# A hybrid decoder trunk on one core: the first FFN's input without its root, turned inside the neighbouring blocks

## What was changed

For the first FFN only, the input that is turned is x times the norm's weights, without the division by the root (scaled). Token block 0 is turned in the middle of token block 1's part of the last GLU block, and token block 1 in the middle of token block 0's part of the first FFN block; the 44 filler transposes and the separate place of the transposes are gone. The squares are summed into scratch in PSUM after the last gate, and one root and one inverse serve both token blocks. The inverse root of each token is applied in the FFN's hidden layer, as the scale of the gate's silu and as a scalar factor on the up half, in all eleven blocks. The second norm keeps its old form.

```diff
--- before.py
+++ after.py
@@ -956,9 +956,6 @@
                         for c in range(TC):
                             gate_of(c)
                     split_hi(act_e, Before, 4 * n + p + PART_SLOTS)
-            act_e.wait_ge(part_used, 4 * GLU_BLOCKS)
-            gate_of(1)
-
             def split_block_end(first_part):
 
                 for p in (2, 3):
@@ -966,22 +963,29 @@
 
             n_hT = [0]
 
-            def round_hT():
-
-                base = 2 * TC * n_hT[0]
-                for c in range(TC):
+            def round_hT(tokens=range(TC)):
+
+                for c in tokens:
                     for k in range(2):
-                        act_e.wait_ge(hT_ps, base + 2 * c + k + 1)
+                        n_hT[0] += 1
+                        act_e.wait_ge(hT_ps, n_hT[0])
                         activation(hT_hi[:, 4 * k:4 * k + 4, c * P:(c + 1) * P],
                                    bank(4 * c + k).rearrange("p (dc t) -> p dc t", dc=4), ACT.Copy).then_inc(hi_sides, 1)
-                n_hT[0] += 1
+
+            def sum_of_squares(c):
+
+                act_e.wait_ge(glu_add, TC * GLU_BLOCKS - 1 + c)
+                activation(bank(2 + 4 * c, 2), x_res[:, c, :], ACT.Square, accum_out=small[:, 8 + c:9 + c]).then_inc(sq_done, 1)
+                n_squares[0] += 1
 
             def gates_of(j):
                 for p in range(w_part(j), w_part(j) + 4):
                     if p == w_part(j) + 3:
                         act_e.wait_ge(part_used, Ffn.parts(p + 1))
                         for c in range(TC):
-                            activation(gate[:, c, :], bank(c)[:, 0:FH], ACT.Silu).then_inc(silu_done, 1)
+                            act_e.wait_ge(rms_inv, 2)
+                            activation(gate[:, c, :], bank(c)[:, 0:FH], ACT.Silu, scale=small[:, 8 + c:9 + c]
+                                       ).then_inc(silu_done, 1)
                     split_hi(act_e, Ffn, p + PART_SLOTS)
 
             def turned(j):
@@ -1002,9 +1006,14 @@
                     else:
                         finish()
 
+            round_hT((0,))
+            act_e.wait_ge(part_used, 4 * GLU_BLOCKS)
+            gate_of(1)
             for c in range(TC):
-                square(c, glu_add, TC * GLU_BLOCKS - 1 + c)
-            round_hT()
+                sum_of_squares(c)
+            round_hT((1,))
+            act_e.wait_ge(sq_done, CH + n_squares[0])
+            root(small[:, 8:8 + TC], D)
             split_block_end(2 * FIRST_FFN)
             gates_of(0)
             turned(0)
@@ -1439,6 +1448,15 @@
                 invert(small[:, 8 + c:9 + c])
                 stt(xn[:, c, :], x_res[:, c, :], small[:, 8 + c:9 + c], gain[:, :], mul, mul).then_inc(xn_ready, 1)
 
+
+
+            def scaled(c):
+
+                dve.wait_ge(gain_in, 16)
+                dve.wait_ge(glu_add, TC * GLU_BLOCKS - 1 + c)
+                n_norm[0] += 1
+                tt(xn[:, c, :], x_res[:, c, :], gain[:, :], mul).then_inc(xn_ready, 1)
+
             for n in range(GLU_BLOCKS):
                 last = n == GLU_BLOCKS - 1
 
@@ -1450,15 +1468,12 @@
 
                 if last:
                     gated(0)
+                    scaled(0)
                 for p in range(2 if last else 4):
                     if p == 3:
                         for c in range(TC):
                             gated(c)
                     split_lo(dve, Before, 4 * n + p + PART_SLOTS)
-            gated(1)
-            for c in range(TC):
-                normalise(c)
-
             def split_block_end(first_part):
 
                 for p in (2, 3):
@@ -1477,7 +1492,8 @@
                     if p == w_part(j) + 3:
                         for c in range(TC):
                             dve.wait_ge(silu_done, TC * j + c + 1)
-                            tt(act[:, c, :], gate[:, c, :], bank(c)[:, FH:2 * FH], mul).then_inc(act_ready, 1)
+                            stt(act[:, c, :], bank(c)[:, FH:2 * FH], small[:, 8 + c:9 + c], gate[:, c, :], mul, mul
+                                ).then_inc(act_ready, 1)
                     split_lo(dve, Ffn, p + PART_SLOTS)
 
             def turned(j):
@@ -1499,15 +1515,19 @@
                     else:
                         finish()
 
-            def lo_hT():
-
-                for c in range(TC):
+            def lo_hT(tokens=range(TC)):
+
+                for c in tokens:
                     for half in range(2):
                         lo_of_side(hT_lo[:, 4 * half:4 * half + 4, c * P:(c + 1) * P],
                                    bank(4 * c + half).rearrange("p (dc t) -> p dc t", dc=4),
                                    hT_hi[:, 4 * half:4 * half + 4, c * P:(c + 1) * P])
 
-            lo_hT()
+            lo_hT((0,))
+            gated(1)
+            scaled(1)
+            lo_hT((1,))
+            invert(small[:, 8:8 + TC])
             split_block_end(2 * FIRST_FFN)
 
             def lambda_products(j):
@@ -2065,7 +2085,7 @@
                                            dc == 0, dc == DC - 1)
                     ins.then_inc(part_used, 1)
 
-            def by_tokens(at, p0, outs, side, sides=None, early=False):
+            def by_tokens(at, p0, outs, side, sides=None, early=False, turned_at=None):
 
 
                 parts = [None] * 4
@@ -2083,6 +2103,15 @@
                             ins.then_inc(part_used, 1)
                         elif early and p == 3:
                             ins.then_inc(block_done, 1)
+                        if (c, p) == turned_at:
+                            turn_tokens(0, 1 - c)
+
+            def turn_tokens(k, c):
+                pe.wait_ge(xn_ready, TC * k + c + 1)
+                for dc in range(DC):
+                    ins = transpose(bank(4 * c, 2)[:, dc * P:(dc + 1) * P], xn[:, c, dc * P:(dc + 1) * P])
+                    if dc % 4 == 3:
+                        ins.then_inc(hT_ps, 1)
 
             def hT_block(dc, c):
                 return both(hT, every, dc, slice(c * P, (c + 1) * P))
@@ -2111,20 +2140,12 @@
                 if n < GLU_BLOCKS - 1:
                     token_blocks(Before, 4 * n, outs, hT_block)
                 else:
-                    by_tokens(Before, 4 * n, outs, hT_block, early=True)
-
-            n_norm = [0]
-
-            def norm_transposes(early, between, b=2):
-                k = n_norm[0]
+                    by_tokens(Before, 4 * n, outs, hT_block, early=True, turned_at=(1, 1))
+
+            def norm_transposes(k, early, between, b=2):
                 for c in range(TC):
                     keep_running((early, between)[c], b)
-                    pe.wait_ge(xn_ready, TC * k + c + 1)
-                    for dc in range(DC):
-                        ins = transpose(bank(4 * c, 2)[:, dc * P:(dc + 1) * P], xn[:, c, dc * P:(dc + 1) * P])
-                        if dc % 4 == 3:
-                            ins.then_inc(hT_ps, 1)
-                n_norm[0] += 1
+                    turn_tokens(k, c)
 
             def gate_up(j, side):
                 token_blocks(Ffn, w_part(j), [bank(c) for c in range(TC)], side)
@@ -2174,12 +2195,11 @@
                         ins.then_inc(part_used, 1)
                     turn(j)
 
-            norm_transposes(44, 0)
-            by_tokens(Ffn, w_part(0), [bank(c) for c in range(TC)], hT_block, sides=2 * ROUNDS)
+            by_tokens(Ffn, w_part(0), [bank(c) for c in range(TC)], hT_block, sides=2 * ROUNDS, turned_at=(0, 1))
             keep_running(18, 6)
             turn(0)
             mixer_pass(hT_block)
-            norm_transposes(15, 27)
+            norm_transposes(1, 15, 27)
 
             def score_products(h):
                 if h % 2 == 0:
```

## What the kernel has to compute

```python
def rms_norm(x, g):
    xf = x.astype(jnp.float32)
    y = xf * lax.rsqrt(jnp.mean(xf * xf, axis=-1, keepdims=True) + RMS_EPS)
    return (y * g.astype(jnp.float32)).astype(x.dtype)

def swiglu(h, w_gate_up, w_down):
    g, u = jnp.split(h @ w_gate_up, 2, axis=-1)
    return (jax.nn.silu(g) * u) @ w_down

# layer 0
h = rms_norm(x, norm_mix_g[0])
y = s5_mixer(h, ...)
a, g = jnp.split(jax.nn.gelu(y) @ ssm_w_glu[0], 2, axis=-1)
x = x + a * jax.nn.sigmoid(g)
h = rms_norm(x, norm_ffn_g[0])
x = x + swiglu(h, ffn_w_gate_up[0], ffn_w_down[0])      # D_FF = 2816
# layer 1: differential attention, then top-2-of-8 expert SwiGLU, then the final norm
```

## Baseline

| what | us |
| --- | --- |
| median of 3 runs | 1280.37 (1279.89 to 1280.47) |
| profiled execution | 1280.67 |
| its span in the trace | 1278.9 |
| TensorE matmuls busy | 1231.2 (96%) |
| VectorE busy | 1018.3 (80%) |
| ScalarE busy | 868.7 (68%) |
| mean granted TensorE clock | 0.988 |

### One profiled run, no edit

The page is one execution under the profiler, slowest core; times in us unless marked ns, Lnnn a source line. Parts: engine busy times, 40 slices in busy tenths (PEclk is TensorE's granted clock), DMA queues, the critical chain, the costliest instruction groups (busy, mean ns, idle before and its releaser), DMA issues.

```text
span 1278.9 us, 20006 instructions
## 1 busy us (share of the span) xinstructions
PE 1231.2 (96%) x6805; PEld 1056.3 (83%) x6805; DVE 1018.3 (80%) x1265; ACT 868.7 (68%) x1074; POOL 75.4 (6%) x84
## 2 busy tenths in 40 slices
PE   3899999999999899999999999999999999999996
PEld 2788888888898788898898898898898898898895
DVE  7975555555557756998998999999999999999995
ACT  8735544444555745777877877877878778778784
POOL 4825000000000000000000000000000000000000
PEclk8899999999999989999999999999999999999999
DMA  7159965565192047999999999999999999999960
GB/s 133 35 144 344 366 196 179 187 197 165 40 323 67 1 150 235 402 391 383 319 395 379 320 391 372 326 393 370 332 389 378 326 386 379 327 379 378 333 234 36
DMA packets 135001, 354.24 MB, mean 277 GB/s; under 512 B 23584, under 2 KB 64736, under 8 KB 123488
## 3 DMA queue, kind: packets, MB, share of 16 engines
q1 hardware_dynamic: 133504, 348.25, 76.1%
q0 software_dynamic: 1440, 5.24, 1.1%
HBM read 347.42 MB, written 3.67 MB: 275 GB/s over the span
## 4 chain that ended last, share of the span: by engine, by line
PE 87%; DVE 8%; ACT 3%; issue 1%; DMA 0%; DVEq 0%; SPq 0%; ACTq 0%
PE ps L2047 26%; PE ps L2049 26%; PE ps L2048 26%; PE ps L1863 5%; ACT hi L477 1%; DVE xin L1395 1%; DVE bp L1400 1%; DVE bp L1366 1%; DVE bp L1365 1%; DVE lo L483 1%; PE ps L1992 1%; PE ps L2384 1%; PE ps L2385 1%; ACT gain L805 0%; ACT L805 0%
## 5 line engine op out<-in xcount | busy, mean ns | idle before, releaser
L483 DVE TENSOR_TENSOR lo<-raw,hi 128x1024 fp32r<-128x1024 f32 (+1 forms) x668 | 756.4, 1169 | 171.4 <-ACT hi L477 153.1
L477 ACT ACTIVATE hi<-raw 128x1024 fp32r<-128x1024 f32 (+1 forms) x674 | 673.7, 1019 | 265.0 <-PE ps L2049 264.1
L2047 PE MATMUL ps<-hi,xeT_hi 128*128 128x512 f32 (+1 forms) x768 | 288.5, 376 | 0.4 <-issue 0.4
L2049 PE MATMUL ps<-hi,xeT_lo 128*128 128x512 f32 (+1 forms) x768 | 285.2, 371 | 0.0
L2048 PE MATMUL ps<-lo,xeT_hi 128*128 128x512 f32 (+1 forms) x768 | 285.1, 371 | 0.0
L2047 PEld LDWEIGHTS ps<-hi,xeT_hi 128*128 128x128 f32 x768 | 144.5, 188 | 20.2 <-issue 0.6
L2049 PEld LDWEIGHTS ps<-hi,xeT_lo 128*128 128x128 f32 x768 | 144.2, 188 | 20.2
L2048 PEld LDWEIGHTS ps<-lo,xeT_hi 128*128 128x128 f32 x768 | 144.3, 188 | 19.6
L2047 PE MATMUL ps<-hi,turned_hi 128*128 128x512 f32 x352 | 137.7, 391 | 0.1
L2049 PE MATMUL ps<-hi,turned_lo 128*128 128x512 f32 x352 | 137.5, 391 | 0.0
L2048 PE MATMUL ps<-lo,turned_hi 128*128 128x512 f32 x352 | 137.1, 389 | 0.0
(11 more groups left out here) (320 smaller groups left out, 1278.1 us busy)
## 6 DMA issues: line engine op xcount, KB each, us to landing
raw<-in_moe_w_gate_up_dram SPq DMA_DIRECT2D x256, 512.0 KB, 6.1
raw<-in_moe_w_down_dram SPq DMA_DIRECT2D x88, 1024.0 KB, 7.3
raw<-in_moe_w_gate_up_dram SPq DMA_DIRECT2D x128, 384.0 KB, 4.0
raw<-in_ffn_w_gate_up_dram SPq DMA_DIRECT2D x44, 512.0 KB, 5.6
raw<-in_attn_w_qkv_dram SPq DMA_DIRECT2D x24, 512.0 KB, 4.7
raw<-in_ffn_w_down_dram SPq DMA_DIRECT2D x22, 512.0 KB, 4.5
raw<-in_ssm_w_glu_dram SPq DMA_DIRECT2D x16, 512.0 KB, 6.4
raw<-in_attn_w_o_dram SPq DMA_DIRECT2D x8, 512.0 KB, 10.0
```

The lines of the kernel that those rows point to most:

```text
L477: nc.scalar.activation(hi[at.slot(p)][:, 0:at.width(p)], raw[r][:, cols], ACT.Copy).then_inc(hi_ready, 1)
L483: dve.tensor_tensor(lo[at.slot(p)][:, 0:at.width(p)], raw[r][:, cols], hi[at.slot(p)][:, 0:at.width(p)].bitcast(F32), ALU.subtract).then_i ...
L2047: mm(o, left[0], right[0], start=first, stop=False)
L2049: return mm(o, left[1], right[0], start=False, stop=last)
```

## Expected

TensorE was taken to bound the kernel where the change acts; from its 7.78 us gap, 1.3 us (start at 142.5) and 0.9 us (transposes) were subtracted, leaving 5.6 us of gain: 1274.8 us, range 1273.6 to 1276.6.

## On the chip

About level: a run takes 0.41% less time than it did.

| | before, us | after, us |
| --- | --- | --- |
| median of 6 runs each | 1280.35 (1279.89 to 1280.71) | 1275.12 (1274.50 to 1275.64) |
| profiled execution | 1280.67 | 1274.50 |
| its span | 1278.9 | 1272.8 |
| TensorE busy | 1231.2 | 1225.2 |

The ratio is 0.9959, 95% interval 0.9947 to 0.9972: 5.2 us faster.

The account below looks back on a forecast made before the run.

Parts of the forecast that it names:

- a gap of 7.78 us: Between GLU and first FFN block, 141.22 to 149.00 us: TensorE has nothing real to do; all the change can win.
- The start of the FFN: First FFN block: token block 0 starts near 142.5 us instead of 149.00, after low-half subtractions end at 142.4; costs 1.3 us.
- The second eight transposes: First FFN block: token block 1's transposes, behind its first two parts, add 0.9 us to TensorE's queue.
- the first gate: End of first FFN block: squares, root and inverse are done before it; no cost was priced.
- It carried through: Rest of the FFN, 163 to 341 us: TensorE busy 177.88 of 178.00 us, so later stages move forward as much.
- The way to the other side: Root and queued weight splits hold first gate and next block, GLU stalls: 1281.5 us; chances 0.05 same, 0.02 slower.

## Looking back

### Why the prediction was right, and where its terms were off

The prediction said: TensorE has a gap of 7.78 us between GLU and FFN, because it waits for the norm's chain; turning x times the weights without the root, inside the neighbouring blocks, closes it but for the transposes themselves; 5.6 us, 1274.8 us. Measured were 5.2 us and 1275.12 us (1280.35 before), within its range. The mechanism is the one it named; two of its sizes and one cost that it left out were off, and partly cancel.

- **The cause.** TensorE's wait for the norm between GLU and FFN is gone: the first FFN product starts at 142.34 instead of 149.00 us. The gain comes in portions. With the arithmetic alone (no root ahead of the transposes, all transposes still between GLU and FFN) the kernel took 1277.07 against 1280.54 us, 3.5 us faster: the table load of 1.28 us, the two squares (1.04 and 1.05 us), the roots and the inverses have left the path, and the first FFN product comes 4.07 instead of 7.78 us behind the GLU. With token block 1's transposes then among the FFN parts, and token block 0's still behind the GLU, it took 1276.48 us, 0.6 us less; the profiles' positions show this step, and the ranges of the runs overlap. With token block 0's inside the last GLU block as well it took 1275.12 us, 1.4 us less: the 1.57 us between transposes and low half, in which TensorE had stood idle, are now filled with GLU matmuls.
- **Token block 1's place alone is worth nothing.** With the old norm and token block 1's transposes among the FFN parts, the first FFN product started at 148.99 us, against 149.00 before, and the kernel took 1282.33 against 1280.54 us. Token block 0 still waited for its root, the moved transposes stood in TensorE's full queue, and in the profiled execution the clock fell to 1.2 GHz behind an idle 1.57 us. One way stays untested: token block 0's sum stood at 137.28 us in the kernel before, but its table load came only at 141.82 us, behind token block 1's gate. The old norm with token block 0's root and transposes moved into the GLU might win a part of the gain; no run shows how much.
- **It was not the fillers' time.** The 44 filler transposes took 4.97 us of TensorE, nearly the gain measured. Without them and with nothing else changed, the kernel took 1281.91 us, 1.4 us more than the 1280.54 with them: the transposes behind them began at 146.31 us, as before (146.33), and at half the clock. They stood inside the wait and held the clock.
- **The start of the FFN.** The prediction let the GLU end at 142.1, VectorE's two low halves at 142.4 and the FFN start at 142.5 us, held by the low halves. Measured: low halves at 142.27, GLU end and FFN start at 142.34 us, with no wait; TensorE's own queue set the start, by 0.07 us. The GLU ran 1.12 us longer where 0.9 was forecast. Of this, 0.16 us is a wait that the prediction put at nothing: TensorE was ready for the transposes at 138.50 us, VectorE's product at 138.60. So the start came 6.66 instead of 6.5 us earlier.
- **The second eight transposes.** They were priced at 0.9 us; the first FFN block grew by 1.00 us, from 11.02 to 12.02. That the block ended 5.66 us earlier, where 5.6 were forecast, is in part luck: this error and that at the start nearly cancel.
- **A term left out: the first gate.** The prediction moved the root onto the gate for nothing. The chain table load, silu, product and transposes is on the path there, once, and it grew: the two silus from 0.66 to 0.84 us, and VectorE's product per token block from 0.417 to 0.480 us in the mean. The next block started 5.44 us earlier, not 5.66. In the ten later blocks the product grew as well, but the lead is still 5.45 us at the end of the FFN, so there it cost nothing: TensorE has the previous block's down products to do meanwhile.
- **It carried through,** as forecast: TensorE was busy for 177.88 of 178.00 us over the rest of the FFN, both before and after. The medians show 5.2 of the 5.4 us, and the runs of each kernel spread over about 1 us.
- **The way to the other side did not come.** It was that the root, behind both squares with a table load, and the weight splits behind it hold the first gate and bring the whole gap back. The root was done at 148.61 and its inverse at 148.81 us; the first silu started at 155.63 us, behind its own table load. Between 142 and 148 us TensorE was busy for 6.00 of 6.00 us.

On the gate's cost, the Trainium skill (ScalarE: Activation LUTs, What ACT_TABLE_LOAD costs) says that each operand that points to one value per partition adds about 93 ns to an activation. The trace agrees: with the root's inverse as its scale a silu took 0.472 us in the median, where it took 0.384 us, 0.09 us more. The same section gives 1283 ns for a table load, which the trace shows too (1.28 us), and about 1380 ns of draining on top. This trace shows none: the split ahead of the load ends at 154.32, the load starts at 154.34, and the silu starts at 155.63 us, 0.01 us behind the load's end. The measurement decides here.

### What to carry to other kernels

A norm's per-token factor commutes with the product over the features, so it can be applied after that product, where there is time for it, and the input can be turned as soon as the residual stands. Ask first what ends the wait: moving token block 1's transposes brought nothing while the root held token block 0's (1282.33 against 1280.54 us), and taking away the fillers cost 1.4 us. Once the factor is out of the way, place the transposes so that the copies behind them, not only they themselves, lie under another block's matmuls, and count what the factor costs at the one gate that is on the path.

### What the runs showed of the hardware

- **The clock fell after idle time, and the fall is not tied to the idle time's length alone.** With the fillers left out, the clock fell during 4.94 us of idleness and was at 1.2 GHz (0.50) until 151 us. After 1.57 us of idleness, with the old norm and token block 1's transposes moved, the clock fell (0.57 over the next 4 us); there 44 filler transposes had come shortly before. After 1.57 us of it in the changed kernel with token block 0's transposes behind the GLU, it stayed at 1.00; there the GLU's full-width matmuls had run up to 1 us before. Two executions don't settle what decides; what the engine did before is one difference between them. The Trainium skill (TensorE: Matmul & The Clock Gate, Part 1: The HAM clock gate) puts it so: "the default state is throttled, and activity releases the throttle", with 1.2 and 2.4 GHz as the two levels. The trace agrees: without the fillers the clock is back at 1.00 from 151 to 157 us, when full-width products run again.
- **An engine busy in the records can still lose the clock.** In the router of the kernel before, TensorE was busy for 2.00 of 2.00 us with products of 8 columns, and the clock was 0.55 in the mean. The same products in the changed kernel kept 1.00. What decides between them stays open.
- **Transposes within a dense stream.** Eight transposes of 128 x 128 f32 within a stream of 512-column products lengthened it by 0.9 to 1.0 us: the first FFN block took 11.02 us without them, and 12.02 us in the changed kernel and 11.93 us (143.79 to 155.72) in the one with token block 0's behind the GLU.
